# Two groups of probability transposes ahead of the values products in a first-layer attention

### Which function is being tuned?

```python
# A
logits = jnp.einsum('btkgd,btskd->btkgs', qg, kg) * HEAD_DIM ** -0.5
logits = jnp.where(valid[:, :, None, None, :], logits, -jnp.inf)
p = jax.nn.softmax(logits, axis=-1)
out = jnp.einsum('btkgs,btskd->btkgd', p, vg)
# B
logits = jnp.einsum('bctkgd,bcskd->bckgts', qg, k) * HEAD_DIM ** -0.5 + bias[None]
logits = jnp.where(valid[None, :, None, None], logits, -jnp.inf)
p = jax.nn.softmax(logits, axis=-1)
out = jnp.einsum('bckgts,bcskd->bctkgd', p, v)
```

### What was edited?

`transpose_probs` takes a range of the step's groups. With `inv_first` (the first layer) the groups 0 and 1 are transposed behind the logits and in front of the values products; the other groups, if any, stay where all were. The second layer's order is as before. No other engine's program is changed.

```diff
-            def transpose_probs(n):
+            def transpose_probs(n, first, stop):
                 j, i = plan.steps[n]
                 job = plan.jobs[j]
-                for x, group in enumerate(plan.pt_groups[n]):
+                for x, group in enumerate(plan.pt_groups[n][first:stop], first):
...
                 if n < n_steps:
                     logits(n)
+                ahead = 2 if plan.inv_first else 0
+                if ahead and 0 <= n - plan.tr_lag < n_steps:
+                    transpose_probs(n - plan.tr_lag, 0, ahead)
                 if 0 <= n - plan.pv_lag < n_steps:
                     times_values(n - plan.pv_lag)
...
                 if 0 <= n - plan.tr_lag < n_steps:
-                    transpose_probs(n - plan.tr_lag)
+                    transpose_probs(n - plan.tr_lag, ahead, None)
```

### What did one profiled run look like?

One profiled execution on the slowest core, in us unless ns is written; L12 is line 12 of the kernel. 1 busy time (PEld: TensorE's weight loads), 2 busy tenths in 40 slices (PEclk: granted clock), 3 DMA queues, 4 the chain that ended last, 5 costly groups with the idle time before them and its releaser, 6 DMA issues. The chain is left out here.

```text
span 2696.2 us, 46796 instructions
## 1 busy us (share of the span) xinstructions
PE 2552.2 (95%) x18127; PEld 2330.3 (86%) x18127; DVE 1709.7 (63%) x3349; ACT 1023.6 (38%) x2250; POOL 1063.6 (39%) x1038
## 2 busy tenths in 40 slices
PE   5999988888899999999999989898999999999999
PEld 4777765666798999999999978678989999999999
DVE  6589988899357444544666656684574554446665
ACT  5445426666524233322211341595233332332110
POOL 5499811111225444444321366334254444442220
PEclk8999989999999999999999989799999999999999
DMA  5122341110301222222423212201012222233322
GB/s 168 31 83 75 108 145 37 45 38 11 129 1 64 73 77 73 80 84 83 130 88 89 64 60 97 75 31 48 1 64 77 74 79 85 73 107 120 92 84 85
DMA packets 126894, 204.12 MB, mean 76 GB/s; under 512 B 14352, under 2 KB 52112, under 8 KB 126544
## 3 DMA queue, kind: packets, MB, share of 16 engines
q1 hardware_dynamic: 108736, 177.77, 20.7%
q10 hardware_dynamic: 17936, 23.35, 2.5%
HBM read 151.64 MB, written 49.43 MB: 75 GB/s over the span
## 5 line engine op out<-in xcount | busy, mean ns | idle before, releaser
L1929 POOL TENSOR_TENSOR ring_lo<-raw,ring_hi 128x512 fp32r<-128x512 f32 x134 | 187.0, 1396 | 428.0 <-ACT ring_hi L1692 428.0
L2546 DVE TENSOR_TENSOR xT<-xT,bank 128x352 f32<-128x352 f32 (+1 forms) x432 | 226.7, 532 | 160.2 <-PE bank L1046 160.2
L1044 PE MATMUL bank<-hT_hi,ring_hi 128*128 128x352 f32 (+1 forms) x864 | 282.2, 327 | 0.0
L1046 PE MATMUL bank<-hT_hi,ring_lo 128*128 128x352 f32 (+1 forms) x864 | 282.0, 326 | 0.0
L1118 PE MATMUL s_banks<-ring_hi,act_hi 128*128 128x512 f32 (+2 forms) x632 | 247.2, 391 | 26.5 <-POOL ring_lo L739 15.4
L1929 POOL TENSOR_TENSOR ring_lo<-s_sum,ring_hi 128x512 fp32r<-128x512 f32 x176 | 230.7, 1322 | 77.7 <-ACT ring_hi L1692 77.7
L1995 POOL TENSOR_TENSOR ring_lo<-raw,ring_hi 128x512 fp32r<-128x512 f32 x88 | 113.5, 1319 | 362.5 <-ACT ring_hi L1697 362.5
L1120 PE MATMUL s_banks<-ring_lo,act_hi 128*128 128x512 f32 (+2 forms) x632 | 239.4, 379 | 0.0
L1119 PE MATMUL s_banks<-ring_hi,act_lo 128*128 128x512 f32 (+2 forms) x632 | 239.0, 378 | 0.0
L1341 PE MATMUL s_banks<-act_hi,ring_hi 128*128 128x272 f32 x704 | 206.0, 293 | 7.8 <-POOL ring_lo L1929 6.3
L1343 PE MATMUL bank<-act_hi,ring_lo 128*128 128x272 f32 x736 | 212.3, 288 | 0.0
(11 more groups left out here) (235 smaller groups left out, 7652.7 us busy)
## 6 DMA issues: line engine op xcount, KB each, us to landing
raw<-in_w_up SPq DMA_DIRECT2D x176, 256.0 KB, 2.9
scratch_h<-h_out_buf SPq DMA_DIRECT2D x88, 272.0 KB, 2.2
raw<-in_w_down SPq DMA_DIRECT2D x88, 256.0 KB, 3.4
h_raw_even<-scratch_h SPq DMA_DIRECT2D x22, 544.0 KB, 6.2
h_raw_odd<-scratch_h SPq DMA_DIRECT2D x22, 544.0 KB, 7.1
raw<-in_w_even SPq DMA_DIRECT2D x40, 256.0 KB, 2.7
raw<-in_w_out SPq DMA_DIRECT2D x32, 256.0 KB, 2.8
scratch_cq<-p_out ACTq DMA_DIRECT2D x18, 256.0 KB, 2.0
```

Source lines behind the costliest of these rows:

```text
L1044: pe.matmul(out, w_hi, x_hi, start=first, stop=False)
L1046: return pe.matmul(out, w_lo, x_hi, start=False, stop=last)
L1929: pool.tensor_tensor(ring_lo[:, sl, :], weight_source(j), ring_hi[:, sl, :].bitcast(F32), ALU.subtract).then_inc(wu_lo, 1)
L2546: dve.tensor_tensor(x, x, ps[:, 0:w], ALU.add).then_inc(dn_add, 1)
```

### How fast was the old version?

| | |
|---|---|
| time, median of 3 (lowest to highest) | 2699.09 us (2691.85 to 2700.2) |
| profiled execution: its time, its span | 2698.05 us, 2696.2 us |
| TensorE busy over the span | 2552.2 us (95%) |
| VectorE, ScalarE, GpSimd busy over the span | 1709.7, 1023.6, 1063.6 us |
| first layer's attention, first transpose of probabilities to last values products | 380.6 to 706.8 us |
| in it, ScalarE: exponentials x144; copies to PT x176 | 104.8 us; 87.8 us |
| in it, TensorE: transposes of probabilities x608; values products, A x656 and B x560 | 89.3 us; 46.5 and 39.1 us |

### What was expected?

It took the first layer's attention to be bound by a cycle through TensorE, VectorE and ScalarE, with no engine full. Per-step losses of 1.2 us (wide) and 0.5 to 1.4 (narrow) made some 66 us over 72 steps: 2765 us, range 2730 to 2795.

### Did it help?

Change in run time: +2.6%.

The changed kernel takes 2765.08 us (median; 2757.11 to 2768.82) against 2698.77 us (2691.85 to 2700.2) before: a ratio of 1.0258 on record, with a 95% interval of 1.0235 to 1.0282 (the two medians by themselves give 1.0246, which lies in it). In the profiled executions the span grew from 2696.2 to 2764.8 us, by 68.6 us. Both kernels do the same work with the same instructions in another order, so the change has to be looked for in waits and in the speed of TensorE.

The account below looks back on a forecast made before the run.

Parts of the forecast that it names:

- ScalarE's circle: First layer's attention: copies wait for products, next exponentials for copies, so ScalarE's work and the products run one after another.
- the closing link: First layer's attention: ScalarE copies a step's transposed probabilities only after the previous step's values products, both using buffer PT.
- extra length: Three steps in four: bank-7 transposes, 0.5 us, and a 0.6 us copy that ScalarE does first, giving 6.7 us.
- the new circle: Five-block step of the first layer's attention: about 5.7 us from products to products, against 5.07 us before.
- the mean wide step: Wide steps of the first layer's attention: an estimated 1.2 us more per step.
- the narrow steps: First layer's attention: with shorter products and copies, an estimated 0.5 to 1.4 us more per step.
- The way by which the kernel could have become faster: Freed buffer removes VectorE waits, some 14 us in band jobs, as much in others; half may count: 2685 us; faster 0.08.

### Why was the prediction right?

The main cause of the loss of 2.58% is that the change put the values products into ScalarE's circle. Before, ScalarE did the exponentials of one step while TensorE did the values products of another. Now the transposes wait for the exponentials, the products stand behind the transposes, ScalarE's copies wait for the products, and its next exponentials stand behind the copies. With both ways from the products to the copies cut, and the transposes left in their early place, the kernel took 2692.5 us against 2693.95 us for the kernel before: a ratio of 1.000 (0.9989 to 1.001). The two ways are the single buffer PT, and the transposes into bank 7, which stand behind the products in TensorE's order and whose copies ScalarE does ahead of those to PT.

- The forecast of 2765 us, 66 us more, met the measured 2765.08 us. The sense, the place and the mechanism were right: the attention of the first layer grew by about 71 us, and nothing behind it took that back in any amount that matters (2 us). That forecast and median agree to a tenth of a microsecond is luck: the four executions lie between 2757.11 and 2768.82 us, and the sum for a five-block step, below, was off.
- The forecast named one way by which the products hold ScalarE, the single buffer PT, as the closing link, and put bank 7 in as extra length. The runs give them other weights. With bank 7 alone served ahead of the products, 39 us came back; with a second PT alone, 13 us; with both, everything. In a turn that uses bank 7 (there are 51 such copies), ScalarE first copies bank 7, and those transposes stand behind the products, so the circle was closed twice there.
- The length of the new circle was put too high. For a five-block step the forecast added up 0.5 us for the second group of transposes, 1.3 for the products, 1.6 for three copies, 1.85 for two exponentials and four handovers of 0.1 to 0.2 us, and took 5.7 us, or 6.7 with bank 7; the trace of the changed kernel has 5.25 and 6.25 us. The four terms without handovers are 5.25 us already. The mis-sized terms are ScalarE's, each with its handover: instructions of ScalarE that follow each other begin sooner than their durations say. From the first copy to the first exponential it was 1.46 us (613.26 to 614.72), though the copies last 1.57; from the first exponential to the transposes that wait for the second it was 1.78 us (614.72 to 616.50). The other two terms were as forecast, each with its handover: transposes 0.58 us, products 1.42 us.
- The forecast went on with 1.2 us more for the mean wide step. Its own terms give 1.4: three steps of 6.7 us and one of 5.7 are 6.45 us on average, against 5.07 in the kernel before. Measured for this job it was 0.93: three steps of 6.25 us and one of 5.25 are 6.0 us.
- The total came out right since the steps lost on average about as much as was put in: 66 us over 72 steps are 0.92 us a step, and the 70.9 us that the attention grew are 0.98. How many steps were counted as wide the forecast does not say, so its sum cannot be redone. From the first values products of the attention to the first of the B jobs, 16 narrow steps of one to four blocks, the time went from 61.3 us (383.3 to 444.6) to 72.2 us (383.5 to 455.7), 0.68 us a step. From there to the last products of a B job, 44 steps, it went from 195.3 to 242.5 us, 1.07 us a step; over the last 12 steps from 66.9 to 79.5 us, 1.05 us a step. The forecast had 0.5 to 1.4 us for the narrow steps and 1.2 for the wide ones, so it held as an average, not step by step.
- The way by which the kernel could have become faster, that VectorE's buffers come free sooner, was real but small. TensorE's wait for the masking before the logits did fall, from 30.7 to 4.2 us; but VectorE's wait for freed buffers grew from 27.1 us (12.7 + 14.4) to 30.3 us (10.4 + 19.9), because the transposes that free them were late. The new wait before the transposes, 82.7 us of idle TensorE against 14.9, took far more than the old one gave.

With the early transposes and both cuts the kernel is no faster than before either, though in one wide stretch its steps take 4.36 us, and 4.79 us with bank 7, instead of 5.07 (products begin at 560.12, 564.48 and 569.27 us). By the same products as above, its first 16 steps took 53.4 us against 61.3 in the kernel before, the next 44 took 198.1 against 195.3, and the last 12 took 71.0 against 66.9. So the early steps gain and the later ones lose it. One place of that loss is TensorE's wait for loads by DMA before the transposes of queries, 11.9 us against 3.2; the rest was not settled.

### What carries over to other kernels?

Before an instruction is moved forward in an engine's order, ask what stands behind it there and who waits for that: everything behind it takes over its wait. Write the circle of one step down as a list of waits and of places in each engine's order, with durations, once for the old order and once for the new one; the longer circle sets the step. A single buffer that never binds can become the closing link through such a move, and if two links close the circle, cutting one shows only part of the price.

### What did the runs show of the hardware?

The granted clock of TensorE fell in a part of the attention that has narrow steps, with no change of the work, by the order alone. (In the first 32 us of the attention it was low in the kernel before too, 0.69.) Stretches of the kernel before:

```profile
445.00:480.00 35.00, 28.17 (x257) 19.49 (x255) 30.89 (x82) 22.48 (x63) 5.27 (x7) 1.00 0.14 47
480.00:520.00 40.00, 32.91 (x336) 24.13 (x334) 34.67 (x96) 26.90 (x73) 5.63 (x9) 1.00 0.11 35
```

Of the kernel after:

```profile
455.00:500.00 45.00, 34.78 (x241) 22.45 (x241) 30.21 (x80) 19.42 (x56) 4.24 (x6) 0.81 0.12 36
500.00:560.00 60.00, 43.89 (x358) 30.33 (x360) 37.24 (x100) 29.86 (x80) 6.73 (x9) 0.89 0.08 27
```

Of the changed kernel with bank 7 served ahead of the products:

```profile
455.00:500.00 45.00, 36.98 (x303) 25.55 (x300) 33.93 (x94) 25.56 (x70) 5.56 (x9) 0.86 0.11 36
500.00:560.00 60.00, 45.92 (x388) 32.74 (x387) 43.75 (x112) 32.85 (x84) 7.50 (x9) 0.89 0.12 40
```

Of the kernel with both cuts:

```profile
445.00:480.00 35.00, 30.51 (x270) 20.67 (x269) 30.50 (x85) 22.95 (x65) 4.40 (x7) 0.95 0.14 47
480.00:520.00 40.00, 31.63 (x284) 23.75 (x285) 31.56 (x87) 24.99 (x64) 6.12 (x8) 0.91 0.12 41
```

The columns are those of the busy times above. A mean of 0.81 is a mixture of the levels 2.4 and 1.2 GHz; in the kernel after TensorE had idled for the exponentials before the transposes. The Trainium skill says in "TensorE: Matmul & The Clock Gate", section "Loop structure matters more than you think", that the loop nest decides whether matmuls stay warm. These rows agree as far as the order inside one loop body goes, with 1.00 before against 0.81 and 0.89 after; the page's example is a wait for DMA, and here it was ScalarE that TensorE waited for.

The clock is a companion of the loss and not its main cause. In the two five-block steps of the changed kernel from 610.83 to 622.33 us it was 1.00, and they are 1.18 and 0.18 us longer than 5.07. With bank 7 served ahead of the products it stayed at 0.86 and 0.89, and 39 us came back. With both cuts it is 0.95 and 0.91, below that of the kernel before, while the time is the same. How much of the loss it carries was not measured by itself. An estimate of the most it can be: from 380 to 707 us before and from 380 to 778 us after, TensorE's busy time grew from 276.2 to 307.3 us and its idle time from 50.8 to 90.7 us, so if a slower clock shows in TensorE's busy time alone, it is at most some 31 of the 71 us.
